# Where the peaks of the third weight group are taken, and where its scale is worked out

### Which function is being tuned?

```python
h = rms_norm(x, ffn_norm, NORM_EPS)
gate, up = jnp.split(h @ w_gate_up, 2, axis=-1)
return x + (jax.nn.silu(gate) * up) @ w_down
```

### What does the change do?

The eight reductions of group 2's peaks leave the down product in tile 2 and stand in gate and up tiles 3 and 4, four in each. The scale of group 2 is no longer worked out behind the low part of tile 4's first operand, but in tile 5 behind its first two operands. The later groups stay as they are. GpSimd's program is unchanged.

```diff
+TILE_PROBES = {3: (0, 1, 2, 3), 4: (4, 5, 6, 7)}
...
                     first_combinations(l, PRODUCT_1.index(r))
-                    if PRODUCT_1.index(r) + 2 in FIRST[EARLY_PROBES:]:
+                    if PRODUCT_1.index(r) + 2 in FIRST[EARLY_PROBES + 1:]:
                         weight_scale(l, FIRST.index(PRODUCT_1.index(r) + 2))
...
                     operand_low(l, s + 4)
                     operand_low(l, s + 5)
+                    if j + 1 == FIRST[EARLY_PROBES]:
+                        weight_scale(l, EARLY_PROBES)
+                    if j in TILE_PROBES:
+                        probe_peak(l, EARLY_PROBES, TILE_PROBES[j][0])
                     up_second(l, j - 1)
                     operand_low(l, s + 6)
                     gate_first(l, j)
                     operand_low(l, s + 7)
+                    if j in TILE_PROBES:
+                        probe_peak(l, EARLY_PROBES, TILE_PROBES[j][1])
                     operand_low(l, s + 8)
                     operand_low(l, s + 9)
                     up_first(l, j - 1)
                     gated(l, j - 1)
+                    if j in TILE_PROBES:
+                        probe_peak(l, EARLY_PROBES, TILE_PROBES[j][2])
                     operand_low(l, s + 10)
                     act_low(l, j - 1)
+                    if j in TILE_PROBES:
+                        probe_peak(l, EARLY_PROBES, TILE_PROBES[j][3])
                     g = group_before(j)
                     if g is not None:
                         n = GROUPS[g]
                         for i in range(2 * n):
                             operand_low(l, s + (11 + i))
-                            if g + 2 < len(GROUPS):
+                            if EARLY_PROBES < g + 2 < len(GROUPS):
                                 for k in range(PROBES // (2 * n)):
                                     probe_peak(l, g + 2, i * PROBES // (2 * n) + k)
```

### What does the profiler show before the change?

The page is one execution under the profiler, slowest core; times in us unless marked ns, Lnnn a source line. Parts: engine busy times, 40 slices in busy tenths (PEclk is TensorE's granted clock), DMA queues, the critical chain, the costliest instruction groups (busy, mean ns, idle before and its releaser), DMA issues. The chain is left out here.

```text
span 1806.5 us, 28979 instructions
## 1 busy us (share of the span) xinstructions
PE 1724.7 (95%) x11280; PEld 1270.5 (70%) x11280; DVE 1314.2 (73%) x2132; ACT 826.2 (46%) x1772; POOL 362.3 (20%) x522
## 2 busy tenths in 40 slices
PE   7999999998899999999999999999888999999998
PEld 6888777775566666666788877777655757575756
DVE  5676888787777777766656678886886777777565
ACT  4233777645243433434333348775534343434252
POOL 4211426441100000000023115362500000000000
PEclk9999999999999999999999999999999999999999
DMA  6253000204343434231223520002233333332222
GB/s 191 61 179 62 25 2 25 71 1 142 117 140 95 141 95 140 61 94 51 67 88 93 148 37 26 1 25 71 69 107 107 128 107 128 107 128 72 70 79 85
DMA packets 135304, 155.16 MB, mean 86 GB/s; under 512 B 5473, under 2 KB 97761, under 8 KB 135169
## 3 DMA queue, kind: packets, MB, share of 16 engines
q1 hardware_dynamic: 120240, 101.79, 19.4%
q0 software_dynamic: 14496, 49.96, 8.4%
q10 hardware_dynamic: 432, 1.57, 0.2%
HBM read 150.15 MB, written 3.15 MB: 85 GB/s over the span
## 5 line engine op out<-in xcount | busy, mean ns | idle before, releaser
L1894 PE MATMUL bank<-w_hi,hT_hi 128*128 128x512 f32 (+1 forms) x624 | 245.8, 394 | 9.6 <-DVE x L1671 7.2
L1896 PE MATMUL bank<-w_hi,hT_lo 128*128 128x512 f32 (+1 forms) x624 | 234.8, 376 | 0.0
L1895 PE MATMUL bank<-w_lo,hT_hi 128*128 128x512 f32 (+1 forms) x624 | 234.3, 375 | 0.0
L1894 PEld LDWEIGHTS bank<-w_hi,hT_hi 128*128 128x128 f32 x624 | 118.5, 190 | 43.2 <-DVE x L1671 10.7
L709 POOL DMA_DIRECT2D probe_f<-in_w_gate_up_dram x64 | 45.5, 713 | 499.2 <-DVE peak_part L1326 497.1
L1896 PEld LDWEIGHTS bank<-w_hi,hT_lo 128*128 128x128 f32 x624 | 118.5, 190 | 21.8
L1895 PEld LDWEIGHTS bank<-w_lo,hT_hi 128*128 128x128 f32 x624 | 118.9, 190 | 17.1
L2216 PE MATMUL bank<-half_hi,w_hi 128*128 128x384 f16 x368 | 120.0, 326 | 5.3 <-issue 2.9
L1456 DVE TENSOR_TENSOR x<-x,bank 128x512 f32<-128x512 f32 x120 | 80.4, 686 | 57.3 <-PE bank L1896 56.8
L1988 PE MATMUL bank<-v,stage 128*128 128x64 bf16 (+1 forms) x2400 | 117.6, 204 | 3.5 <-DVE stage L1588 3.5
L1988 PEld LDWEIGHTS bank<-v,stage 128*128 128x128 f16 x2400 | 105.8, 99 | 20.2 <-issue 10.2
(11 more groups left out here) (244 smaller groups left out, 4570.9 us busy)
## 6 DMA issues: line engine op xcount, KB each, us to landing
probe_f<-in_w_gate_up_dram POOLq DMA_DIRECT2D x64, 512.0 KB, 5.7
x_raw<-in_w_gate_up_dram SPq DMA_DIRECT2D x44, 512.0 KB, 5.4
w_raw<-in_w_gate_up_dram SPq DMA_DIRECT2D x44, 512.0 KB, 4.9
w_raw<-in_w_in_dram SPq DMA_DIRECT2D x36, 512.0 KB, 4.1
w_raw<-in_w_down_dram SPq DMA_DIRECT2D x36, 512.0 KB, 3.8
probe_a<-in_w_gate_up_dram POOLq DMA_DIRECT2D x16, 512.0 KB, 4.6
w_raw<-in_w_out_dram SPq DMA_DIRECT2D x16, 512.0 KB, 3.7
probe_a<-in_w_gate_up_dram POOLq DMA_DIRECT2D x16, 256.0 KB, 4.0
```

The lines of the kernel that those rows point to most:

```text
L1894: pe.matmul(out, a_hi, b_hi, start=first, stop=False)
L1895: pe.matmul(out, a_hi, b_lo, start=False, stop=False)
L1896: return pe.matmul(out, a_lo, b_hi, start=False, stop=last)
```

### How fast was the old version?

| | |
|---|---|
| median of 3 runs | 1812.04 us (1807.92 to 1815.51) |
| profiled execution | 1808.47 us |
| its span in the profile | 1806.5 us |
| TensorE (PE) busy | 1724.7 us, 95% |
| VectorE (DVE) busy | 1314.2 us, 73% |
| ScalarE (ACT) busy | 826.2 us, 46% |
| GpSimd (POOL) busy | 362.3 us, 20% |
| granted TensorE clock, mean | 0.987 |

### Faster or slower?

New time over old: 1.0058, so slower.

The kernel after takes 1821.12 us, the median of 10 runs (1815.52 to 1827.78); the kernel before took 1811.6 us in 10 runs beside them. The ratio is 1.0058, with a 95% interval from 1.0035 to 1.0081: slower by about 10 us. Taken by the ratio, the 1812.04 us that the forecast started from become about 1822.5, at the range's lower end.

What follows compares the result with a forecast made beforehand. TensorE was taken to bound the stage, idling only at named waits. Per layer -5 + 12 + 1.5 + about 1 = +9.5 us, twice +19, so 1831 us, range 1822 to 1842; slower 89%, same 7%, faster 4%.

Steps and rivals of the forecast that it cites:

- The trip and the stop behind it: Tile 5: row peaks take about 16 us to DRAM and back, VectorE idles, TensorE stands still about 12 us per layer.
- The counter-case: Tile 5: trip far shorter where no other transfers run, say 6 us; stall falls to 2 us, time about 1807 us.
- The gain: Tile 2's down product: TensorE's 5.1 us wait on VectorE's late adds goes altogether, about 10 us over both layers.
- The small terms: Per layer: 1.5 us for tile 4's reductions, about 1 for lower clock and probe loads beside weights of tiles 4 and 5.

### Why was the prediction right in direction and too high?

The main cause of the slowdown is that the last reduction and the scale now stand too close together. The last reduction stands at the end of tile 4, the peaks need 15.4 us to DRAM and back, and VectorE reaches the scale 1.0 us after their write is issued (493.2 and 492.17). VectorE stood idle for 13.9 us, and TensorE for 13.0 us in the first layer and 11.9 in the second. Neither place costs this by itself: with the scale at its new place and the reductions where they were, the kernel took 0.9973 of the time before, and with the reductions one tile earlier 0.9978. Stretches below run from one start of VectorE's first sum for up, which comes once a tile, to the next. The one from mid tile 4 to mid tile 5 grew by 14.8 and 15.3 us. Against that stands a gain of 14 us per layer in the stretch with tile 2's down product, and a loss of 4.5 to 6 us in the tile between. What is left is 5.4 and 6.9 us per layer in the profiled executions, and 9.5 us in the medians (1811.6 to 1821.1).

**The trip and the stop behind it: right.** The forecast took 16 us for the trip from the rows of before and a stop of TensorE of about 12 us; 15.4 and 13.0 (11.9) came. The counter-case, a trip of 6 us, did not occur; by the forecast's own terms it would have given -5 + 2 + 2.5 = -0.5 us per layer and so 1811 us, not the 1807 that stood there.

**But the trip was not the only thing to wait for.** With the wait for the trip taken away and all else as in the change, the kernel still took as long as the kernel before (ratio 1.0012), because the weights of tile 6 came late as well: their loads were issued 0.4 us after the 0.5 KB write of the peaks, and landed 11.7 to 13.9 us after issue. With the write moved just behind those loads they landed in 3.7 to 4.6 us, and the ratio fell to 0.9940. So the change had two causes for one stop; taking away the trip's wait gave about 8 us, and taking away both gave 21. A wait's length in a profile tells what it hides only when nothing else is late under it.

**The gain: the mis-sized term.** The forecast put the gain at 5 us per layer, TensorE's wait on VectorE's late adds of the down product; it measured 13.8 and 14.3. The step that failed was to take that one wait for the whole gain. TensorE's waits of the kernel before, 425 to 560 us, are four (total us, times, longest us):

```profile
PE bank L1894 <- DVE x L1456: 5.1, 1, 5.1
PE bank L2216 <- ACT stage L1015: 3.1, 1, 3.1
PE bank L2216 <- ACT stage L1035: 1.8, 1, 1.8
PE bank L2216 <- issue: 0.8, 1, 0.8
```

They add up to 10.8 us, and the change leaves none of them in tiles 2 and 3. Behind the first comes a stretch at half clock (below), and the clock is at 0.50 again in 484 to 486 us, behind the wait of 3.1. The waits on ScalarE stand behind tile 4's weights, which ScalarE turns into high parts: their loads were issued while the write of the peaks was under way and landed in 9.5 us (median), against 4.2 after the change.

Two runs weigh these parts. With the scale at its new place, the reductions left in the down product and only the write moved behind tile 4's loads, these landed in 3.8 to 4.6 us; no wait on ScalarE was left in tile 3, and the stretch from mid tile 2 to mid tile 3 fell from 44.6 and 44.8 us to 39.0 and 38.4, while the wait on the adds stayed at 5.2 and 5.0. With the scale alone moved it was 42.4 and 44.8. So 3 to 6 us of the 14 belong to the late weights, and about 8 to the place of the reductions. That place holds up two things: the adds, and the low parts that release the loads of tile 4's weights, which were issued 30.3 us after the first sum for up of tile 1 before and 20.4 after. No run tells these two apart. With the reductions put behind each six adds, TensorE's wait on the first six was gone, but it stood 3.9 us for the second six, the loads were issued after 33.2 us, the stretch was 42.0 us, and the kernel took 0.9976 of the time before.

The clock's share can be seen in the kernel before. Here the wait on the adds ran from 447.5 to 452.6 us (us; busy and count of PE, PEld, DVE, ACT, POOL; granted clock, DMA share, GB/s):

```profile
448.00:452.00 4.00, 0.00 (x0) 0.00 (x0) 2.51 (x4) 0.33 (x1) 1.12 (x2) 0.70 0.95 299
452.00:456.00 4.00, 3.37 (x8) 2.73 (x9) 4.00 (x7) 0.00 (x0) 0.71 (x1) 0.50 0.69 223
456.00:458.00 2.00, 2.00 (x9) 1.60 (x9) 2.00 (x3) 0.00 (x0) 0.44 (x1) 0.89 0.00 0
458.00:460.00 2.00, 2.00 (x11) 1.63 (x10) 1.93 (x4) 0.00 (x0) 0.28 (x1) 1.00 0.45 92
```

Matmuls that start every 0.23 us at the full clock start every 0.43 us until 456.2 us. That is about 1.8 us for the nine of them, on top of the wait of 5.1. The Trainium skill, "TensorE: Matmul & The Clock Gate", Part 1, says that the gate passes half the clock after idling and the full clock again once the engine has been busy; the rows agree, with 0.50 and 1.00.

**The small terms: too small.** For probe loads, lower clock and reductions in tile 4 the forecast added 2.5 us. The tile from mid tile 3 to mid tile 4 alone grew by 4.5 and 5.9 us, to 18.7 and 20.4; a tile without reductions takes 13.4 to 13.7. Four reductions of 1.2 us in a tile put off the release of the next weights: the loads of tiles 4 and 5 were issued 17.9 us apart. Beside two of the pieces that GpSimd loads, those of tile 5 then landed in 5.6 to 6.7 us where those of tile 4 had taken 3.7 to 4.6, and TensorE waited 3.4 and 0.5 us. How much is the late release and how much the pieces, no run separates. The same tile takes 18.6 us without the trip's wait and with a later scale, and 13.6 (14.6 in the second layer) where the reductions stayed in tile 2.

**In sum**, per layer of the forecast: -5 + 12 + 2.5 = +9.5. Measured in the first layer: -13.8 + 14.8 + 4.5 = +5.5. The gain was 8.8 us larger than forecast and the costs 4.8 us; that the sum came so near is in part luck, for the two errors cancel. Had the trip been the only thing to wait for, the change without its wait would have been about 1% faster than the kernel before (1792 us was expected); it was the same, and the second cause had to be taken away to see the gain.

What stays open: why a write of 128 values of 4 bytes takes 7 to 10 us, and how it holds the loads. Two things were seen. Loads issued behind it moved little while it ran: 31 to 103 GB/s from 494 to 500 us in the kernel after, with the DMA engines 60 to 87% busy, where loads alone reach 300 GB/s. And one load whose data had come was reported landed only beside the write. For the latter the Trainium skill, "DMA: Bandwidth & Descriptors", section "Queues, rings and completion order", has a rule: a transfer's completion count is a strongly ordered write, which lands only after every earlier write of the same DMA engine, across its queues. The trace can be read that way: a load that stopped moving data at 1370.6 us counted as landed at 1374.5, the write at 1374.6. It does not prove it, for that load was issued 0.3 us ahead of the write, and the 9 other pairs issued ahead of it landed before it. For the slow movement of data no run here isolates a cause.

### What carries over to other kernels?

Before moving work that ends in a round trip through DRAM, time the trip from its first instruction to its consumer (15 to 16 us here) and place the consumer at least that far behind; here VectorE, ScalarE and TensorE all stood still behind it. Look for the loads that share the trip's stretch: issue the small write just behind the weight loads, or in mid-tile when they have landed. Holding back bulk prefetch until the next weights are asked for also took their landing, with the reductions in tiles 2 and 3, from 9.5 to 10.4 us down to 3.8 to 4.6, but its worth in time, about 3 to 5 us, is not clear of the noise. Moving the write alone, with the reductions left in the down product, gained nothing over moving the scale (ratios 0.9980 and 0.9973), as the next weights then met the prefetch. With the reductions in tiles 2 and 3, the write behind the loads and the pieces held back, the kernel took 1791.7 us where the kernel before took 1813.2 (ratio 0.9906, 0.9873 to 0.9939). And read a gain from all the waits of the bottleneck in the stretch, with the half-clock stretches behind them and the loads that the moved work holds up, and not from the one wait that the work ends.

### What did the runs show of the hardware?

A write of 0.5 KB from 128 partitions to one row in DRAM took 6.6 to 10.7 us to land in the traces of these kernels (7.1 to 10.4 in those before and after the change), longer than a 512 KB load (3.6 to 5 us with nothing beside it).

Every load of gate and up weights issued while such a write was under way landed after it, by 2.1 us at least. Issued within 1.1 us of the write it landed 11.0 to 13.9 us after its issue, issued 4 to 4.6 us behind the write 7.8 to 11.5, and issued later still 5.2 to 9.7 (once 13.8). Of the loads issued 0.3 to 2.3 us ahead of it all but one landed in 3.7 to 6.0 us.

TensorE stood from 495.7 to 508.75 us in the kernel after: its granted clock was 1.00 from 496 to 498, 0.50 from 500 to 512, and 1.00 from 514. In the kernel before it stood from 447.5 to 452.6: the clock was 0.50 from 450 to 456 and 1.00 from 458.
